# First norm's scale and shift folded into the router weights and the first gathered tokens; normalised rows by two engines; router and table steps reordered

**Profiler page.** One profiled execution on the slowest core, in us unless ns is written; L12 is line 12 of the kernel. 1 busy time (PEld: TensorE's weight loads), 2 busy tenths in 40 slices (PEclk: granted clock), 3 DMA queues, 4 the chain that ended last, 5 costly groups with the idle time before them and its releaser, 6 DMA issues.

```text
span 1143.9 us, 20294 instructions
## 1 busy us (share of the span) xinstructions
PE 972.7 (85%) x8113; PEld 507.8 (44%) x8114; DVE 406.9 (36%) x997; ACT 267.5 (23%) x417; POOL 17.0 (1%) x44
## 2 busy tenths in 40 slices
PE   8999999996679989666969969696995999969974
PEld 8899999742124434111414314141442443423431
DVE  6977777732113323111313213131331332312324
ACT  6634364311112212011212212121221222211211
POOL 4000000000000000000000000000000000000000
PEclk9999999998879989787989989798998999989987
DMA  9664267979998999999999999999999999999996
GB/s 352 270 242 148 75 275 291 391 308 425 436 429 349 439 425 437 431 432 433 429 438 425 438 425 437 430 433 433 429 438 424 439 424 438 430 432 433 430 422 258
DMA packets 22107, 442.36 MB, mean 387 GB/s; under 512 B 2752, under 2 KB 4288, under 8 KB 6592
## 3 DMA queue, kind: packets, MB, share of 16 engines
q1 hardware_dynamic: 21792, 441.54, 91.2%
q10 hardware_dynamic: 288, 0.43, 0.1%
HBM read 440.33 MB, written 1.05 MB: 386 GB/s over the span
## 4 chain that ended last, share of the span: by engine, by line
DMA 65%; PE 30%; DVE 3%; issue 1%; ACT 1%; SPq 0%; DVEq 0%
DMA ring<-in_w_gu 42%; DMA ring<-in_w_dn 23%; PE bank L918 7%; PE bank L603 5%; PE bank L956 4%; PE bank L604 4%; PE bank L605 4%; PE bank L850 1%; DVE split L1161 1%; PE bank L835 1%; PE bank L670 1%; DMA ring<-in_w_in 0%; PE bank L813 0%; PE bank L796 0%; PE bank L648 0%
## 5 line engine op out<-in xcount | busy, mean ns | idle before, releaser
L918 PE MATMUL bank<-ring,arena 128*32 128x512 f32 x3136 | 416.3, 669 | 127.3 <-DMA ring<-in_w_gu 125.8
L918 PEld LDWEIGHTS bank<-ring,arena 128*32 128x32 f32 x3136 | 139.8, 121 | 370.8 <-issue 190.9
L956 PE MATMUL bank<-ring,arena 128*32 128x512 f32 x1568 | 183.9, 599 | 24.8 <-DMA ring<-in_w_dn 24.7
L1505 DVE TENSOR_SCALAR arena<-bank 128x256 f32<-128x256 f32 x49 | 20.8, 424 | 449.0 <-PE bank L918 449.0
L1128 ACT ACTIVATE arena<-arena 128x256 f32<-128x256 f32 x49 | 20.5, 418 | 463.3 <-DVE arena L1505 463.3
L956 PEld LDWEIGHTS bank<-ring,arena 128*32 128x32 f32 x1568 | 66.6, 110 | 105.0 <-issue 80.1
L603 PE MATMUL bank<-split 128*128 128x256 f32 (+1 forms) x352 | 109.4, 311 | 3.2 <-DVE split L1168 1.8
L604 PE MATMUL bank<-split 128*128 128x256 f32 (+1 forms) x352 | 107.6, 306 | 0.0
L605 PE MATMUL bank<-split 128*128 128x256 f32 (+1 forms) x352 | 107.4, 305 | 0.0
L1161 DVE TENSOR_TENSOR split<-ring,split 128x1024 fp32r<-128x1024 f32 x58 | 71.5, 1233 | 25.1 <-ACT split L989 24.8
L1134 ACT ACTIVATE arena_split<-bank,arena 128x512 fp32r<-128x512 f32 x49 | 33.7, 687 | 199.2 <-PE bank L956 199.2
(11 more groups left out here) (264 smaller groups left out, 761.5 us busy)
## 6 DMA issues: line engine op xcount, KB each, us to landing
ring<-in_w_gu SPq DMA_DIRECT2D x61, 4096.0 KB, 28.9
ring<-in_w_dn SPq DMA_DIRECT2D x30, 4096.0 KB, 21.9
ring<-in_w_in SPq DMA_DIRECT2D x10, 2048.0 KB, 10.0
ring<-in_w_gu SPq DMA_DIRECT2D x4, 2048.0 KB, 9.6
ring<-in_w_branch SPq DMA_DIRECT2D x2, 2048.0 KB, 8.3
ring<-in_w_dn SPq DMA_DIRECT2D x2, 2048.0 KB, 9.1
ring<-in_w_gu SPq DMA_DIRECT2D x4, 1024.0 KB, 25.8
ring<-in_w_dn SPq DMA_DIRECT2D x4, 1024.0 KB, 25.4
```

The costliest lines, as they stand in the source:

```text
L918: last = pe.matmul(bank[0][SLOTS * q:SLOTS * (q + 1), :], xgT[:, c % 2, c // 2, :], piece(PIECES_E * step + k)[:, o:o + 512], start=(c == ...
L956: last = pe.matmul(bank[2][r:r + SLOTS, :], actT[:, f % 2, SLOTS * (f // 2):SLOTS * (f // 2 + 1)], piece(PIECES_E * step + GU_PIECES)[:, f ...
```

**Old kernel.**

| what | value |
|---|---|
| median of 3 runs | 1146.19 us (1145.17 to 1146.56) |
| the profiled execution, its time | 1146.12 us |
| its span in the profile | 1143.9 us |
| mean granted TensorE clock | 0.926 |
| busy: TensorE, VectorE, ScalarE | 85%, 36%, 23% |
| read from HBM | 440.33 MB, 386 GB/s over the span |
| chain that ended last | DMA 65%, TensorE 30%, VectorE 3% |

**Task.**

```python
def layer_norm(x, g, b):
    mu = jnp.mean(x, -1, keepdims=True)
    var = jnp.mean(jnp.square(x - mu), -1, keepdims=True)
    return (x - mu) * lax.rsqrt(var + LN_EPS) * g + b

mix = hybrid_mixer(x, ...)                        # ends with y @ w_o
h = layer_norm(DN_ALPHA * x + mix, ln1_g, ln1_b)  # 256 x 1024
logits = h @ w_router + b_router                  # 256 x 32
top_v, top_e = lax.top_k(logits, 4)
gate = softmax(top_v)
# for each expert e and the rows of h that chose it
gu = h_e @ w_gu[e] + b_gu[e]                      # 1024 -> 2048
glu, lin = min(gu[:, :1024], 7), clip(gu[:, 1024:], -7, 7)
y_e = (glu * sigmoid(1.702 * glu) * (lin + 1)) @ w_dn[e] + b_dn[e]
out = layer_norm(DN_ALPHA * h + sum(gate * y_e), ln2_g, ln2_b)
```

**Modification.** The scale and the shift of the first norm are no longer applied before the router. GpSimd multiplies the router weights by the scale and sums the shift times the weights into a row that one more matmul adds to the logits. VectorE makes only the statistics and a quarter of the normalised rows, ScalarE the other three quarters. The tokens of item 0 are gathered without scale and shift, and VectorE applies both to them after their transposition; on the whole of h it applies them behind the tables, ahead of its loop over the items. The four PSUM banks of the sums are opened with zeros instead of the scaled residual, and the residual is added behind expert 0. The mask is kept once instead of three times, the first pick is made with one operation where three stood, most of the keep_busy products go, ScalarE copies the transposed gates, and TensorE loads the end of expert 0 before the item tables, hands each expert's end on as the next one's begin, and has the first round of the ring unrolled.

```diff
-PARAM_ROWS = dict(mqk=0, mo=8, fq=12, fk=16, gm=20, gf=28, cw=36, cb=68, ng=76, gate=80)
-N_PARAM = 81
+PARAM_ROWS = dict(mqk=0, mo=8, fq=12, fk=16, gm=20, gf=28, cw=36, cb=68, ng=76, l1g=80, l1b=88, gate=96)
+N_PARAM = 97
...
+            pool.wait_ge(wr_in, 16)
+            pool.wait_ge(par_in, 16)
+            link(pool.tensor_tensor(wr_parts, wr[:, :, :], l1b.unsqueeze(2).to_broadcast([P, KC, E]), ALU.mult))
+            pool.tensor_tensor(wr[:, :, :], wr[:, :, :], l1g.unsqueeze(2).to_broadcast([P, KC, E]), ALU.mult)
+            pool.memset(ones_f, 1.0)
+            for half in (4, 2):
+                link(pool.tensor_tensor(wr_parts[:, 0:half, :], wr_parts[:, 0:half, :], wr_parts[:, half:2 * half, :], ALU.add))
+            pool.tensor_tensor(wr_b, wr_parts[:, 0, :], wr_parts[:, 1, :], ALU.add).then_inc(wr_sb, 1)
             kw = dict(allow_small_or_imprecise_dtypes=True, channel_multiplier=0)
             pool.iota(iota_e, pattern=[[1, E]], base=0, **kw)
             pool.iota(iota_slot, pattern=[[1, SLOTS]], base=0, **kw)
+            pool.iota(iota_slot1, pattern=[[1, SLOTS]], base=1, **kw)
...
-            def open_sums(tt):
-
-                for j in range(2):
-                    pe.matmul(bank[4 + 2 * tt + j][:, :], aident[:, :], h[:, tt, j * 512:(j + 1) * 512],
-                              start=True, stop=False, skip_group_check=True)
-
-            pe.wait_ge(wr_in, 16)
+            def add_residual():
+
+                pe.wait_ge(h1_sb, TT)
+                for tt in range(TT):
+                    for j in range(2):
+                        pe.matmul(bank[4 + 2 * tt + j][:, :], aident[:, :], h[:, tt, j * 512:(j + 1) * 512],
+                                  start=False, stop=False, skip_group_check=True)
+
             for tt in range(TT):
                 for g in range(2):
-                    pe.wait_ge(h1_sb, 2 * tt + g + 1)
+                    if tt == 1 and g == 0:
+                        pe.wait_ge(hat_dve, 1)
+                    else:
+                        pe.wait_ge(hat_act, 2 * tt + g + 1 - tt)
                     for c in range(4):
                         f = 4 * g + c
                         last = pe.transpose(bank[4 + 2 * tt + g][:, c * P:(c + 1) * P], h[:, tt, f * P:(f + 1) * P], ident[:, :])
                     last.then_inc(hT_ps, 1)
-                if tt == 1:
-                    keep_busy(12, 3)
+                pe.wait_ge(wr_sb, 1)
+                pe.matmul(bank[tt][:, 0:E], ones_f, wr_b, start=True, stop=False)
                 for c in range(KC):
                     if c % 4 == 0:
                         pe.wait_ge(hT_a, 2 * tt + c // 4 + 1)
 
                     last = pe.matmul(bank[tt][:, 0:E], hT[:, c, tt * P:(tt + 1) * P], wr[:, c, :],
-                                     start=(c == 0), stop=(c == KC - 1))
+                                     start=False, stop=(c == KC - 1))
                 last.then_inc(lg_ps, 1)
-                if tt == 0:
-                    open_sums(0)
-                    keep_busy(26, 7)
-
-            open_sums(1)
-            keep_busy(6, 2)
+
+            pe.wait_ge(ownerT_sb, 1)
+            pe.wait_ge(ydn_sb, 1)
+            for tt in range(TT):
+                for j in range(2):
+                    pe.matmul(bank[4 + 2 * tt + j][:, :], ownerT[0:64, tt, :], ydn_hi[0:64, :], start=True, stop=False,
+                              skip_group_check=True)
+            keep_busy(10, 3)
 
             for tt in range(TT):
                 pe.wait_ge(mask_sb, tt + 1)
-                pe.matmul(bank[2][0:96, 2 * E:2 * E + 1], mask3[:, tt, :, :].rearrange("p g e -> p (g e)"), ones_b[:, 0:1],
-                          start=(tt == 0), stop=(tt == TT - 1)).then_inc(cnt_ps, 1)
-            pe.matmul(bank[2][:, 0:E], below[:, :], mask3[:, 0, 0, :], start=True, stop=True)
-            pe.matmul(bank[2][:, E:2 * E], ones_b[:, :], mask3[:, 0, 0, :], start=True, stop=False)
-            pe.matmul(bank[2][:, E:2 * E], below[:, :], mask3[:, 1, 0, :], start=False, stop=True).then_inc(cnt_ps, 1)
-            keep_busy(12, 0)
+                for g in range(3):
+                    pe.matmul(bank[2][E * g:E * (g + 1), 2 * E:2 * E + 1], mask_b[:, tt, :], ones_b[:, 0:1],
+                              start=(tt == 0), stop=(tt == TT - 1))
+            pe.matmul(bank[2][:, 0:E], below[:, :], mask_b[:, 0, :], start=True, stop=True)
+            pe.matmul(bank[2][:, E:2 * E], ones_b[:, :], mask_b[:, 0, :], start=True, stop=False)
+            pe.matmul(bank[2][:, E:2 * E], below[:, :], mask_b[:, 1, :], start=False, stop=True).then_inc(cnt_ps, 1)
+            keep_busy(6, 0)
...
-            pe.matmul(bank[0][:, 0:E], nbB[:, :], start_w[:, :], start=True, stop=True).then_inc(end_ps, 1)
-            keep_busy(3, 2)
+            pe.matmul(bank[1][:, 2 * E:3 * E], nbB[:, :], start_w[:, :], start=True, stop=True).then_inc(end_ps, 1)
+            keep_busy(3, 0)
             turn_tokens(1)
-            pe.wait_ge(gpg_sb, 1)
-            for tt in range(TT):
-                last = pe.transpose(bank[2][0:64, T + tt * P:T + (tt + 1) * P], gpg[:, tt, :], ident[:, :])
-            last.then_inc(gpgT_ps, 1)
+            pe.wait_ge(bias3_in, 12 * 16)
+
+            def turn_gates():
+
+                pe.wait_ge(gpg_sb, 1)
+                for tt in range(TT):
+                    last = pe.transpose(bank[2][0:64, T + tt * P:T + (tt + 1) * P], gpg[:, tt, :], ident[:, :])
+                last.then_inc(gpgT_ps, 1)
+
+            def item_tables():
+
+                pe.wait_ge(gpgT_sb, 1)
+                pe.wait_ge(own_sb, 1)
+                for tt in range(TT):
+                    pe.matmul(bank[1][:, tt * ITEMS:(tt + 1) * ITEMS], gpgT[0:32, tt, :], own[0:32, :], start=True, stop=True)
+                    last = pe.matmul(bank[2][:, tt * ITEMS:(tt + 1) * ITEMS], gpgT[32:64, tt, :], own[32:64, :],
+                                     start=True, stop=True)
+                last.then_inc(item_ps, 1)
+
+            def load_end(e):
+
+                return pe.value_load(items_end[0:1, bass.ds(e + 1, 1)], min_val=1, max_val=MAX_ITEMS)
+
+            turn_gates()
             pe.wait_ge(tables, 1)
-            pe.wait_ge(bias3_in, 12 * 16)
-            n = pe.value_load(items_end[0:1, E:E + 1], min_val=E, max_val=MAX_ITEMS)
-
-            pe.wait_ge(gpgT_sb, 1)
-            pe.wait_ge(own_sb, 1)
-            for tt in range(TT):
-                pe.matmul(bank[1][:, tt * ITEMS:(tt + 1) * ITEMS], gpgT[0:32, tt, :], own[0:32, :], start=True, stop=True)
-                last = pe.matmul(bank[2][:, tt * ITEMS:(tt + 1) * ITEMS], gpgT[32:64, tt, :], own[32:64, :],
-                                 start=True, stop=True)
-            last.then_inc(item_ps, 1)
-
-            def expert(e, step, tail_parts=1):
-
-                begin, end = (pe.value_load(items_end[0:1, bass.ds(e + k, 1)], min_val=k, max_val=MAX_ITEMS) for k in range(2))
+            end = load_end(0)
+            item_tables()
+
+            def expert(e, step, begin=None, end=None, tail_parts=1):
+
+                if begin is None:
+                    begin = pe.value_load(items_end[0:1, bass.ds(e, 1)], min_val=0, max_val=MAX_ITEMS)
+                if end is None:
+                    end = load_end(e)
...
+            expert(0, 0, 0, end)
+            add_residual()
+            for step in range(1, RING):
+                end = expert(step, step, end)
+            with pe.Fori(1, E // RING) as t:
+                end = None
                 for step in range(RING):
-                    expert(t * RING + step, step)
+                    end = expert(t * RING + step, step, end)
+            end = None
             for e in range(E - E % RING, E):
-                expert(e, RING + e, TAIL_PARTS if e == E - 1 else 1)
-            scatter_last(n + 1)
+                end = expert(e, RING + e, end, tail_parts=TAIL_PARTS if e == E - 1 else 1)
+            scatter_last(end + 1)
...
+            def normalise(tt, j):
+                half = h[:, tt, j * 512:(j + 1) * 512]
+                sc.wait_ge(rstd1, tt + 1)
+                sc.activation(half, half, ACT.Identity, bias=lshift[:, tt:tt + 1], scale=lrstd[:, tt:tt + 1]).then_inc(hat_act, 1)
+
             first_std(0)
+            normalise(0, 0)
+            normalise(0, 1)
 
             for tt in range(TT):
                 for g in range(2):
                             bank[4 + 2 * tt + g][:, :].rearrange("p (c t) -> p c t", t=P)).then_inc(hT_a, 1)
                 if tt == 0:
                     first_std(1)
+                    normalise(1, 1)
...
+                if isinstance(n, int):
+                    return
                 sc.wait_ge(xgT_ps, n)
                 sc.copy(xgT, bank[3][:, 0:KC * SLOTS].rearrange("p (c b s) -> p c b s", b=TILES, s=SLOTS)).then_inc(xgT_sb, 1)
 
             take_tokens(1)
+            sc.wait_ge(gpgT_ps, 1)
```

(85 more changed lines are left out.)

**Effect.** Change in run time: -0.6%.

| | before | after |
|---|---|---|
| median | 1146.06 us (6 runs, 1145.12 to 1146.56) | 1139.39 us (6 runs, 1139.36 to 1141.41) |
| ratio, 95% interval | | 0.994 (0.993 to 0.9951) |
| the profiled execution, its time | 1146.12 us | 1139.46 us |
| its span | 1143.9 us | 1137.7 us |
| mean granted clock | 0.926 | 0.936 |

The kernel is faster by 6.7 us, where 4.4 were forecast; by the interval of the ratio the gain is between 5.6 and 8.0 us. The direction held, the size was too small: the time lies at the very lower end of the range. These are the stretches of the kernel after that answer to the earlier trace rows (us; busy of PE, PEld, DVE, ACT, POOL; granted clock; DMA share; GB/s).

The account below looks back on a forecast made before the run. A serial chain from the mixer's last product to expert 0 was taken as the bound, with weight transfers behind it. Gains of 4.9 us, less 0.5 for TensorE's clock, gave about 4.4: 1141.8 us, range 1139.2 to 1144.8.

Parts of the forecast that it names:

- The serial chain ahead of expert 0 pays one for one: Mixer's last product to expert 0: what this chain loses, the first free piece and all that follows should gain one for one.
- Norm and router: First norm through first pick: last sum 1.4 us earlier, centring and scaling 1.7, filler and mask 0.6, first pick 0.4.
- The last sum of the residual: Start of the first norm: VectorE reaches this sum at about 211.9 us instead of 213.33, a gain of 1.4 us.
- From that sum to the second transposes: First norm: centring (1.27 us) and scaling (1.42) give way to work split over two engines, estimated at 1.0; gain 1.7 us.
- The rest, forecast as 1.0 for filler, mask and first pick: Router: filler before the second logits and three mask copies go, 0.6 us; one operation before the first pick, 0.4.
- The register loads: Ahead of expert 0: loading one table entry early, with a constant begin, takes perhaps 0.8 of the 1.50 us of issue.
- TensorE's clock: Through the first expert: 0.5 us taken off the gain, since much filler goes and the clock is already 0.66 there.
- The two mis-sized terms: Ahead of and under expert 0: the register loads, a gain of 0.8 us, and TensorE's clock, a loss of 0.5.
- The strongest way to the other side: TensorE's clock falls from the first transposes on; logits, gather and first expert lose 5 to 6 us: about 1147 us.
- The work moved aside: Residual sums behind expert 0, VectorE's scale and shift under it: both have slack while the next weights are on their way.

**Where the prediction was right, and where it was wrong.**

**The serial chain ahead of expert 0 pays one for one: right.** The prediction said that the transfers stand still until expert 0 has used its first 4 MB piece of weights and so frees its place, and that whatever the chain gains, all that follows gains. The transfer into that place was issued at 229.13 instead of 235.92 us, the span fell by 6.2 us and the time by 6.7 us. In eight profiles of seven different kernels that issue lay between 229.13 and 237.67 us, and the rest of the span behind it was 907.8 to 909.1 us in every one; from 400 to 1100 us the transfers ran at 432 GB/s before and after. This is the main cause of the measured gain: 6.79 us off the path from the mixer's last product to the first freed piece, of which 5.35 come before expert 0 starts.

**Norm and router, forecast 4.1 us: right, measured 3.9.** The item tables start at 224.75 instead of 228.61 us. Of this the norm is the larger part: with the old norm put back and TensorE kept busy by filler, the kernel took 1142.14 us, and the transfer was issued 2.9 us later than in the kernel after, counted from the mixer's last product. The last sum of the residual came 1.34 us earlier (forecast 1.4), since VectorE no longer had the full normalisation of the first tokens in front of it. From that sum to the second transposes it took 4.69 us before (213.33 to 218.02, the end of VectorE's scaling) and 2.99 after (211.99 to 214.98): 1.7 us, as forecast. The rest, forecast as 1.0 for filler, mask and first pick, came to 0.8.

**The register loads, forecast 0.8 us: too small, measured 1.5.** TensorE's wait between item tables and expert 0 was 1.50 us of issue, and the prediction kept nearly half of it. In the kernel after, the first product of expert 0 follows at 225.43 us on the last of the tables at 225.38, with no issue between them on the chain. Putting the loads back brought 1.06 us of issue back; putting the new loads alone into the kernel before made it 3.6 us faster (1142.51 us), and in its trace 1.6 us of that are this wait and 1.4 the clock.

**TensorE's clock, forecast as a loss of 0.5 us: wrong in sign, measured as a gain of 1.44.** This is the step that failed most. The prediction read the granted clock of 0.66 at the first expert as a risk that less filler would enlarge. It was a cost already paid, and one to be won: from the start of expert 0 to the issue of the transfer the kernel before took 5.14 us, the kernel after 3.70, with the same 32 products. All four profiles with the full clock there show 3.70 us; the one with the lower clock nearly all the way, with the old register loads put back, shows 6.40. The two mis-sized terms, 1.9 and 0.7 us, explain the distance between 4.4 and 6.8 us (the norm and the router, 0.2 us short of their forecast, take a little of it back).

**The strongest way to the other side, the clock falling from the first transposes on for 5 to 6 us, about 1147 us: the fall is real, but this kernel was not seen to do it.** With the old norm put back and the filler left out, TensorE stood idle for 2.42 us between the first logits and the second transposes, the clock was at its lower level from there until 236 us, and the kernel took 1147.05 us, as slow as before. With 54 small products in those places it took 1142.14 us. So such a fall cost 4.9 us by the medians and 6.1 us in the traces, up to the transfer. That this kernel's time meets the 1147 us is chance, as it also carries 2.9 us of the old norm; the kernel after with such a fall would take 1144.3 to 1145.5 us (an estimate: 1139.4 and 4.9 to 6.1). That the filler could be dropped fits the new norm's leaving no such wait: the second transposes start at 214.98 us, right behind the first logits.

**How sure the 1.44 us are.** The difference of 1.44 us is read from one profile of each kernel, and other executions of the kernel after show that the clock isn't settled by the instructions alone. In one of them the same program had a clock of 0.50 around 220 and 227 us, issued the transfer 2.55 us later after the mixer's end and took 1142.06 us, 2.6 us more; 7 of 10 executions took 1139.2 to 1139.5. Whether the quiet stretch of the register loads causes the fall was tested by putting 24 small products into it: in that profile the clock had fallen before they began, and the time was 1145.88 us, no different from before. With the old register loads put back into the kernel after, the clock also fell at 225.4 us, before the wait for them began. So that wait by itself is not shown to be the cause. That loading the registers earlier keeps the clock up under expert 0 is seen in one profile, the fastest of nine executions, and fits the median of 1142.51 us with that change alone, but which part of the sparse stretch ahead of expert 0 pulls the clock down stays open.

**The work moved aside cost little.** VectorE's four passes of 1.22 us over h end at 231.94 us, and its first operation on expert 0's products still waits 0.55 us for TensorE. The residual sums, 3.70 us of TensorE behind expert 0, push the next down-projection's transfer from 14.07 to 17.82 us behind the first freed piece's; the transfers ahead of it were still under way then, with a DMA share of 0.97 in 245 to 250 us. Behind the first freed piece's transfer the span still runs 908.6 us in the kernel after and 908.0 before; that is within the spread of all profiles (907.8 to 909.1), so a cost of some tenths of a microsecond is neither shown nor excluded.

**What to carry to other kernels.**

Where a stage bound by transfers is preceded by a serial chain during which the buffers are full, measure the chain up to the instruction that frees the first buffer, its clock included, and not up to the start of the stage: here the last 7.3 us, from the item tables to the freed piece, gave 2.9 of the 6.8 us in these two traces, with none of TensorE's products changed in them. Treat a lowered granted clock in the stretch that a change shortens as a possible gain as well as a risk, and remove filler only where real work has closed the wait that it covered. What is left to win in this way is small: in the kernel after the DMA share is 0.15 in 228 to 229 us, 0.00 in the next microsecond and full again from 230, so that a chain shorter by more than some 2 us would meet the transfers' own rate (argued from the trace, not tried).

**What the runs showed of the hardware that was not expected.**

- The granted clock differs between executions of the same instructions. In the kernel before it fell at about 230.3 us, with filler put behind the item tables, which leaves all instructions up to 229 us the same, at about 228.3, and with only the register loads moved not at all. The kernel after showed 1.00 throughout in one profile and 0.50 twice in another, although TensorE waited for no more than 0.7 us at a time in either. The Trainium skill, "TensorE: Matmul & The Clock Gate", section "What's actually happening", puts it so: "the default state is throttled, and activity releases the throttle", and adds that the watch on this activity is free-running, not tied to the program. By that the moment of a fall may differ from run to run, and these profiles agree.
- With the old norm and no filler the clock went from 1.00 to 0.50 inside an idle stretch of 2.42 us, at about 215.4 us, and stayed there for some 20 us in which TensorE was busy most of the time; only inside expert 0, at about 235.9 us, did it come back.
- Filler that starts once the clock has fallen runs at the lower level itself: 24 products took 2.74 us, while 42 took 2.51 us at full clock. Put in the critical path it gave back what it earned.
- With the register loads right ahead of expert 0's loop TensorE spent 1.50 us of issue there in the kernel before and 1.06 us in the kernel after with the old loads. With the value loaded one step earlier and handed on, expert 0 follows on the item tables with no wait of that kind on the chain.
